# Layer 0's third scale rows carried in the spare cells of the mixer's gate units and summed by VectorE in the RWKV chain

## The chip, the cores and the metric

The kernel runs on one core of one Trainium2 chip. The metric is the device time of one execution in microseconds (us). Before the change it is 1403.44 us, the median of three runs (1399.76 to 1404.1).

## The reference

A trunk of two layers over 256 tokens of 1024 channels, all in fp32. Each layer adds a half-step FFN, a token mixer and a second half-step FFN to `x`; each of the three has a norm that is scaled and shifted by columns of `mod`, which depends on the conditioning vector `c` alone:

```python
cond = jax.nn.silu(c)
for l in range(DEPTH):
    mod = cond @ ada_w[l] + ada_b[l]                  # (1024,) @ (1024, 9216)
    sh0, sc0, gt0, sh1, sc1, gt1, sh2, sc2, gt2 = jnp.split(mod, 9, axis=-1)
    h = modulate(rms_norm(x, norm_g[l, 0]), sh0, sc0)
    x = x + (0.5 * (1 + gt0))[:, None, :] * swiglu(h, ffn_w_in[l, 0], ffn_w_out[l, 0])
    h = modulate(rms_norm(x, norm_g[l, 1]), sh1, sc1)
    x = x + (1 + gt1)[:, None, :] * token_mixer(h, ...)   # RWKV-7 and mLSTM branches, two gates
    h = modulate(rms_norm(x, norm_g[l, 2]), sh2, sc2)
    x = x + (0.5 * (1 + gt2))[:, None, :] * swiglu(h, ffn_w_in[l, 1], ffn_w_out[l, 1])
```

What the change touches is `sc2` of layer 0: columns 7168 to 8191 of `cond @ ada_w[0]`, first needed by the norm behind layer 0's mixer.

## The kernel before, in words

**Engines.** Five instruction streams are written by hand and tied by semaphores. TensorE (PE) does the matmuls, VectorE (DVE) and ScalarE (ACT) prepare and take up their results, SyncE (SP) issues the loads of weights, GpSimd (POOL) those of `ada_w`. Each stream runs in the order of the code. `Steps` (line 217) numbers an engine's instructions and lets another wait for one by name: `PE.at(l, "n")`, `DV.at(l, "x16")`.

**The weight ring.** All weights of FFN and mixer go through `ring`, 12 cells of 1024 columns. `ring_places` (line 92) gives each use its cells at build time. SP's `room` (line 527) waits on `slot_free` until PE has read what stood there before; then the loads are issued, and `landed` (line 456) is what readers wait for. In the mixer the ten projection units, the eight gate units (`U_GATES + ct`, ct 0 to 7) and the four branch units have three cells each, and follow one another round the same places: unit 3 goes where unit 0 stood, unit 4 where unit 1 stood, and so on. A gate unit fills two of its three cells (2048 of 3072 columns); the third stays empty.

**Loading a gate unit** (lines 572 to 591). Eight pieces of 128 KB. The first seven go out over three lanes, each piece behind the one before it in its lane; the eighth waits for all lanes, and its landing is the unit's. SP does nothing else meanwhile.

**Using the gate units.** Units 0 and 1 are used by two products (`pair`). The matmuls of units 2 to 7 are spread over the RWKV chain as filler: `gate_steps` (line 145) numbers 16 steps to a unit, and `GATE_PLACES` says how many stand at which place (`num` five, `n` eight, `a` eight, `b` eight, ...), beginning with step 32. So place `a` is steps 45 to 52, and its fourth step, 48, is the first that needs unit 3 (line 2178, `pe.wait_ge(*landed(l, use))`).

**The RWKV chain.** Small block products on PE, each followed by a copy, mask, transpose or add on DVE or ACT that the next product waits for: the products are named in order `n`, `p2`, `px 4`, `px 8`, `x 8`, `g32`, `x 32`, ... On DVE they are in `masked`, `flipped`, `power` and the lines from 1715 on. Between them DVE mostly waits.

**`mod`.** POOL loads `ada_w` in stages of 1 MB (line 711, two buffers `ada_stage`). DVE multiplies each row tile with its entry of `cond` and adds it to `ada_acc` (`ada_sums`, line 1077): a block of 1024 columns is 4 stages, one `tensor_scalar` and seven `scalar_tensor_tensor`, then two transposes and two reductions (`ada_turned`). PE's `ada_columns` (line 1906) turns the sums into columns. `ada_blocks` (line 159) says which blocks are done beside which FFN: beside layer 0's first FFN six of them (`gt0` to `sc2`), spread over its steps by `units_at`. At its end `ffn_down` (line 1207) puts columns 16 to 63 into `mod`. `factors` (line 1107) makes gate, shift and scale of a norm from `mod`.

Of the kernel before, what the change touches and what calls it, by code (L numbers as in the profile page):

```python
# [28 lines left out]
ALU = mybir.AluOpType  # L29
ACT = mybir.ActivationFunctionType  # L30
AXX = mybir.AxisListType.X
# [84 lines left out]

PAIRS = (("k 1", 2, 0, (2, 0), (2, 128)), ("q 1", 0, 1, (5, 128), (5, 256)), ("mk 0", 2, 0, (6, 0), (6, 128)),
# [39 lines left out]
def ada_blocks(l, half):  # L159


    if half == 0:
        return [(l, 2 * D + n * WIDE_BLOCK) for n in range(2 if l else 0, 6)]
    return [(l, 8 * D)] + [(l + 1, n * WIDE_BLOCK) for n in range(4) if l + 1 < DEPTH]
# [86 lines left out]
def trunk(nc, numbers, x_in, c_in, ada_w, ada_b, norm_g, ffn_w_in, ffn_w_out, mix_w_in, rwkv_mu, rwkv_w0,  # L251
          rwkv_w_up, rwkv_a0, rwkv_a_up, rwkv_g_up, rwkv_k_k, rwkv_k_a, rwkv_r_k, rwkv_ln_g, rwkv_ln_b,
          conv_w, conv_b, gate_b, mlstm_ln_g, branch_r, branch_m, w_out, final_g, out):
    with ExitStack() as ctx:  # L254
# [194 lines left out]
        def full_of(l, use):  # L449
            return slot_full[(l * USES + use) % FULLS]  # L450

        def t_sums_done(l, name):

            return 4 * (1 + [(None, "start"), (0, "mixer"), (0, "half 1"), (1, "mixer")].index((l, name)))
# [68 lines left out]
        def _(sp):  # L523
# [3 lines left out]
            def room(l, use):  # L527

                u, before = l * USES + use, RING[l * USES + use][1]
                if before >= 0:  # L530
                    sp.wait_ge(slot_free, before + 1)
                waited[0] = max(waited[0], before + 1)
                assert u < FULLS or waited[0] >= u - FULLS + 1, u

# [26 lines left out]
            for l in range(DEPTH):  # L561
# [10 lines left out]
                def piece(n, use, dst, source):  # L572

                    if n == PIECES - 1:
# [3 lines left out]
                        return  # L578
                    lane = n % LANES
                    if n >= LANES:  # L580
                        sp.wait_ge(lane_full[lane], 16 * in_lane[lane])
# [3 lines left out]
                for ct in range(KT):  # L585
                    use = U_GATES + ct
                    room(l, use)
                    for n in range(PIECES):
                        col, k = (C_GR, C_GM)[n % 2] + ct * P, slice(n // 2 * 2, n // 2 * 2 + 2)
                        piece(n, use, view(slot(l, use, 2048), 2, 8, P)[:, n % 2, k], win[:, k, col:col + P])  # L590
# [475 lines left out]
        def _(dv):  # L1066
# [140 lines left out]
            def ffn_down(l, half):  # L1207
# [12 lines left out]
                if half == 0:  # L1220
                    if l:
                        free(V.tensor_tensor(mod[:, 16:32], mod_next[:, 16:32], par_a[:, R_ADA + 16:R_ADA + 32],
                                             ALU.add))
                    first = 32 if l else 16
                    link(l, V.tensor_tensor(mod[:, first:64], ps[:, 7, 0:64 - first],
                                            par_a[:, R_ADA + first:R_ADA + 64], ALU.add))
                    factors(l, "half 0", 16, 24, 0.5, R_NORM + 8)
# [203 lines left out]
            for l in range(DEPTH):  # L1431
# [267 lines left out]
                def power(label):  # L1699
# [8 lines left out]
                    flipped(f"{label} turned", pt[:, 8:16], px[:, 0, 8:16])  # L1708

                def masked_mk(g):  # L1710
                    dv.wait_ge(*PE.at(l, f"kr {g}"))
                    for h in range(2):
# [9 lines left out]
                     "x 1")  # L1722
                masked(o32, "o32", 1)
                dv.wait_ge(*AC.at(l, "p2"))
                flipped("p2t", pt, px[:, 0])
                power("px 4")
                power("px 8")
                grow("x 8", px[:, 1])
                dv.wait_ge(*DV.last(l))
                flipped("x16", xt, px[:, 1])  # L1730
                masked_mk(0)
                grow("x 32", xt)
                dv.wait_ge(*DV.last(l))
                flipped("x64", pt, xt)
                for r in range(4):
                    rows, at = slice(32 * r, 32 * r + 32), 32 * (r % 2)
                    free(V.tensor_copy(xf[rows, :, at:at + 32], xt[rows, :, :]))
                masked_mk(1)
                dv.wait_ge(*PE.at(l, "xo"))
# [3 lines left out]
                                     view(pend[:, :, :].rearrange("p g c -> p (g c)"), 4, 4)[:, :, 1:3].unsqueeze(3)  # L1743
                                     .broadcast_to([P, 4, 2, 64]), ALU.mult))
                dv.wait_ge(*PE.at(l, "mrb"))
                for h in range(2):
# [3 lines left out]
                for n, bank in ((0, 1), (1, 0)):  # L1750
                    dv.wait_ge(*PE.at(l, f"uz {n}"))
                    free(V.tensor_copy(uz[:, 8 * n + 1:8 * n + 8:2, :], quad(bank)), f"uz {n}")

                def by_chunk(a):
                    return a.rearrange("p (q c) n -> p c q n", q=4)
                dv.wait_ge(*PE.at(l, "gt"))
                free(V.tensor_tensor(by_chunk(gt_s), ps[:, 2:4, 0:256].rearrange("p c (q n) -> p c q n", q=4),
                                     by_chunk(diag), ALU.add), "gt")
                dv.wait_ge(*PE.at(l, "qt"))
                for g in range(2):  # L1760
# [16 lines left out]
                head_sums(l, y_heads, 16, 64, y_squares, "r")  # L1777
                head_scaled(l, y_heads, 16, 64, "r")
                for p in range(4):
                    scratch = y_tmp[:, p % 2, :]  # L1780
# [41 lines left out]
                link(l, V.tensor_tensor(t2, m22, t1, ALU.subtract), "out t2")  # L1822
                free(V.tensor_tensor(t4, m21, t2, ALU.subtract), "out t4")
                factors(l, "mixer", 40, 48, 1.0, R_NORM + 16)
                out_weight_sums(2)
                for p in range(3):
# [41 lines left out]
        def _(pe):  # L1868
# [234 lines left out]
            for l in range(DEPTH):  # L2103
# [517 lines left out]
                for p in range(2):  # L2621
                    both, a11, a12, a22, s1, s2, s3, s4 = out_pair(p)
                    pe.wait_ge(*DV.at(l, f"out s1 {p}"))
                    seventh(both[:, 5, :], s1, t1)
                pe.wait_ge(*DV.at(l, "merge 3"))
                for p in range(3):
                    both, a11, a12, a22, s1, s2, s3, s4 = out_pair(p)
# [67 lines left out]
```

## Time and profile before

| | |
|---|---|
| median of three runs | 1403.44 us |
| the profiled execution's own time | 1401.57 us |
| its span, first to last instruction | 1399.8 us |
| mean granted TensorE clock | 0.998 |
| PE busy | 1380.5 us (99%) |
| DVE busy | 1035.5 us (74%) |
| ACT, POOL busy | 299.8 us (21%), 68.4 us (5%) |
| read from HBM | 280.10 MB |

Times of the trace count from the span's start. A line of a timeline is a run of like instructions: start, length, engine, source line, tiles and shapes, how many, and in brackets how long the engine stood idle before it and what released it. The ends of PE's lines are modelled and overlap the next start, so PE's pace is read from starts. Most of PE's instructions carry one line number, 1870, a helper's; tiles and counts tell them apart. `SPq` is SP issuing a transfer; the time is that of the issue, not of the transfer.

### The profile page before, as it was taken

The page shows a single profiled execution, that of the slowest core. Times are in us where ns is not written, and L with a number is a line of the kernel's source. Part 1 is how long each engine was busy: PE and PEld are TensorE (multiplying, and loading weights), DVE is VectorE, ACT ScalarE, POOL GpSimd, SP SyncE. Part 2 cuts the span into 40 slices and gives each one's busy share as a digit, 9 for nine tenths or more (in the row PEclk, how much of TensorE's full clock was granted, in tenths as well). Part 3 has the DMA queues.
Part 4 walks back from the last instruction along what each step waited for, and adds up shares of the span by engine and source line. Part 5 has one row for each costly group of instructions (what it writes and reads, how often), then busy time and mean ns, then how long its engine had stood idle before and what let it go on. Part 6 is the DMA issues. An engine that isn't in the chain of part 4 may idle for free.

```text
span 1399.8 us, 30879 instructions
## 1 busy us (share of the span) xinstructions
PE 1380.5 (99%) x13632; PEld 1304.0 (93%) x13632; DVE 1035.5 (74%) x1738; ACT 299.8 (21%) x580; POOL 68.4 (5%) x137
## 2 busy tenths in 40 slices
PE   7999999999999999999999999999999999999998
PEld 3999999889988999999999999988898889999998
DVE  5899889778723769987888886887883365856565
ACT  3111101452322031110031110034432302211101
POOL 5010000000000000100000000000000000000000
PEclk9999999999999999999999999999999999999999
DMA  9999785443433758887767886544434257456530
GB/s 347 329 339 324 284 313 174 140 141 104 115 75 122 240 183 276 280 298 292 244 217 248 274 283 241 174 126 143 146 96 105 72 198 241 154 184 205 202 129 31
DMA packets 218085, 283.14 MB, mean 202 GB/s; under 512 B 15272, under 2 KB 183584, under 8 KB 217952
## 3 DMA queue, kind: packets, MB, share of 16 engines
q1 hardware_dynamic: 199008, 211.12, 47.1%
q0 software_dynamic: 17952, 69.21, 14.0%
q8 instruction: 107, 1.75, 0.5%
q10 hardware_dynamic: 992, 0.85, 0.2%
q14 instruction: 26, 0.21, 0.0%
HBM read 280.10 MB, written 1.05 MB: 201 GB/s over the span
## 4 chain that ended last, share of the span: by engine, by line
PE 97%; SPq 1%; DMA 1%; issue 0%; DVE 0%; ACT 0%; ACTq 0%; DVEq 0%
PE ps L1870 96%; DMA arena<-in_ada_w_dram 1%; PE ps L1874 1%; SPq L559 0%; SPq L554 0%; PE ps L2367 0%; DVE hT L1855 0%; DVE x L1257 0%; ACT xn L718 0%; ACTq L254 0%; SPq L552 0%; SPq L551 0%; DVEq L1854 0%; ACTq L1060 0%
## 5 line engine op out<-in xcount | busy, mean ns | idle before, releaser
L1870 PE MATMUL ps<-hT,ring 128*128 128x128 f32 (+2 forms) x2384 | 373.4, 313 | 1.3 <-ACT hT L718 1.3
L1870 PEld LDWEIGHTS ps<-hT,ring 128*128 128x128 f32 (+1 forms) x2384 | 333.7, 191 | 32.3 <-issue 8.3
L1870 PE MATMUL ps<-y_both,arena 128*128 128x128 f32 x2304 | 266.6, 275 | 1.0 <-issue 1.0
L1870 PEld LDWEIGHTS ps<-y_both,arena 128*128 128x128 f32 x2304 | 261.8, 192 | 1.5 <-issue 1.5
L1870 PE MATMUL ps<-arena 32*32 32x32 f32 (+6 forms) x4368 | 203.5, 230 | 3.0 <-issue 3.0
L1870 PEld LDWEIGHTS ps<-arena 32*32 32x32 f32 (+3 forms) x4368 | 192.6, 138 | 12.1 <-issue 10.6
L1870 PE MATMUL ps<-arena,ring 128*128 128x128 f32 (+1 forms) x1344 | 190.8, 294 | 0.0
L1870 PEld LDWEIGHTS ps<-arena,ring 128*128 128x128 f32 x1344 | 175.2, 192 | 6.6
L1084 DVE SCALAR_TENSOR_TENSOR ada_acc<-ada_stage,cond,ada_acc 128x1024 f32<-128x1024 f32 (+1 forms) x119 | 149.0, 1252 | 5.5 <-DMA ada_stage<-in_ada_w_dram 1.5
L1870 PE MATMUL ps<-y_both,ring 128*128 128x128 f32 (+1 forms) x1024 | 150.8, 301 | 0.0
L1870 PEld LDWEIGHTS ps<-y_both,ring 128*128 128x128 f32 x1024 | 138.7, 192 | 6.5
L711 POOL DMA_DIRECT2D ada_stage<-in_ada_w_dram x64 | 45.7, 714 | 901.4 <-DVE ada_acc L1084 637.5
L1870 PE MATMUL ps<-hT,arena 128*128 128x128 f32 x640 | 78.0, 275 | 0.0
L1870 PEld LDWEIGHTS ps<-hT,arena 128*128 128x128 f32 x640 | 74.7, 192 | 0.0
L1313 DVE TENSOR_TENSOR arena<-ring 128x512 f32<-128x512 f32 x44 | 30.3, 690 | 47.1 <-PE ps L1870 46.9
L718 ACT ACTIVATE xn<-ps 128x128 f32<-128x128 f32 (+2 forms) x22 | 7.9, 358 | 267.6 <-PE ps L1870 267.6
L1187 DVE TENSOR_TENSOR raw<-raw,ps 128x256 f32<-128x256 f32 x40 | 16.8, 420 | 61.1 <-ACT raw L782 60.9
L774 ACT ACTIVATE raw<-ps 128x256 f32<-128x256 f32 x40 | 15.4, 386 | 189.9 <-PE ps L1870 189.9
L718 ACT ACTIVATE arena<-ps 128x512 f32<-128x512 f32 (+4 forms) x66 | 34.0, 537 | 93.6 <-PE ps L1870 83.0
L1298 DVE TENSOR_TENSOR arena<-ring 128x1024 f32<-128x1024 f32 x40 | 48.8, 1219 | 4.2 <-DMA ring<-in_ffn_w_in_dram 4.2
L1304 DVE TENSOR_TENSOR arena<-ring,arena 128x1024 f32<-128x1024 f32 x40 | 49.0, 1225 | 1.4
L1302 DVE TENSOR_TENSOR arena<-arena,ring 128x1024 f32<-128x1024 f32 x40 | 48.7, 1218 | 0.0
(316 smaller groups left out, 1389.5 us busy)
## 6 DMA issues: line engine op xcount, KB each, us to landing
ring<-in_ffn_w_in_dram SPq DMA_DIRECT2D x86, 1024.0 KB, 7.7
ada_stage<-in_ada_w_dram POOLq DMA_DIRECT2D x66, 1024.0 KB, 5.9
ring<-in_ffn_w_out_dram SPq DMA_DIRECT2D x44, 1024.0 KB, 6.8
ring<-in_mix_w_in_dram SPq DMA_DIRECT2D x128, 128.0 KB, 2.3
ring<-in_mix_w_in_dram SPq DMA_DIRECT2D x12, 1024.0 KB, 6.0
ring<-in_mix_w_in_dram SPq DMA_DIRECT2D x6, 1536.0 KB, 6.5
ring<-in_mix_w_out_dram SPq DMA_DIRECT2D x8, 1024.0 KB, 5.0
ring<-in_mix_w_in_dram SPq DMA_DIRECT2D x14, 512.0 KB, 6.6
```

The costliest lines, as they stand in the source:

```text
L711: po.dma_start(wide_stage(v), unit_rows(layer, col, h)).then_inc(ada_full[v % 2], 16)
L718: nc.scalar.activation(out_, in_, func, **kw).then_inc(*AC.step(label))
L774: nc.scalar.activation(part[:, 0, :], ps[:, bank_x, 0:256], ACT.Copy).then_inc(x_copied, 1)
L1084: V.scalar_tensor_tensor(dst, stage[:, k, :], cond[:, k0 + k:k0 + k + 1], dst, ALU.mult, ALU.add).then_inc(ada_done, 1)
L1187: free(V.tensor_tensor(part[:, 0, :], part[:, 0, :], ps[:, bank_w, 0:256], ALU.add))
L1298: V.tensor_tensor(s1, a21, a22, ALU.add).then_inc(w_summed, 1)
L1302: V.tensor_tensor(s2, s1, a11, ALU.subtract).then_inc(w_summed, 1)
L1304: V.tensor_tensor(s4, a12, s2, ALU.subtract).then_inc(w_summed, 1)
L1313: V.tensor_tensor(s1, a21, a22, ALU.add).then_inc(w_summed, 1)
L1870: return nc.tensor.matmul(out_, lhsT, rhs, start=start, stop=stop, **kw)
L1874: return nc.tensor.transpose(out_, in_, ident[0:n, 0:n])
```

## The change

Block 5 (`sc2`) is taken out of the work beside layer 0's first FFN (`ada_blocks` gives five blocks instead of six). Its 4 MB are loaded by SP instead: the 128 rows of `ada_w` that belong to gate unit ct go into that unit's third cell, as two pieces of 256 KB ahead of its eight. DVE sums them in eight instructions, `late 0` to `late 7`, placed between the steps of layer 0's RWKV chain; behind the RWKV norm it turns and reduces them, PE makes the columns behind `merge 3`, and DVE puts them into `mod`. A third cell may be overwritten only when its `late` sum is done, so `room` has a new wait; the first one is that of unit 3, for `late 0`. Layer 1 computes as before.

```diff
+LATE_COL, LATE_PIECES = 7 * D, 2
+def late_rows_before(use):
+    cells = lambda u: set(range(RING[u][0], RING[u][0] + CELLS[u]))
+    return [ct for ct in range(KT) if U_GATES + ct < use < NC + N_MIX and cells(U_GATES + ct) & cells(use)]
...
     if half == 0:
-        return [(l, 2 * D + n * WIDE_BLOCK) for n in range(2 if l else 0, 6)]
+        return [(l, 2 * D + n * WIDE_BLOCK) for n in range(2, 6) if l] or \
+            [(l, 2 * D + n * WIDE_BLOCK) for n in range(5)]
...
+        def late_rows(l, ct):
+            return slot(l, U_GATES + ct)[:, 2048:3072]
...
                 waited[0] = max(waited[0], before + 1)
+                if l == 0 and late_rows_before(use):
+                    sp.wait_ge(*DV.at(0, f"late {late_rows_before(use)[-1]}"))
...
-                    lane = n % LANES
-                    if n >= LANES:
+                    lane = min(range(LANES), key=lambda m: in_lane[m])
+                    if in_lane[lane]:
                         sp.wait_ge(lane_full[lane], 16 * in_lane[lane])
...
                 for ct in range(KT):
                     use = U_GATES + ct
                     room(l, use)
+                    for n in range(LATE_PIECES if l == 0 else 0):
+                        part = slice(n * 512, n * 512 + 512)
+                        piece(n, use, late_rows(l, ct)[:, part],
+                              ada_w[0, ct * P:ct * P + P, LATE_COL + n * 512:LATE_COL + n * 512 + 512])
...
+                def late(ct):
+                    if l:
+                        return
+                    wide = ada_acc[:, :, :].rearrange("p a b -> p (a b)")
+                    dv.wait_ge(*landed(l, U_GATES + ct))
+                    if ct:
+                        dv.wait_ge(*DV.at(l, f"late {ct - 1}"))
+                        free(V.scalar_tensor_tensor(wide, late_rows(l, ct), cond[:, ct:ct + 1], wide,
+                                                    ALU.mult, ALU.add), f"late {ct}")
+                    else:
+                        free(V.tensor_scalar(wide, late_rows(l, ct), cond[:, 0:1], None, ALU.mult), f"late {ct}")
...
                 masked(o32, "o32", 1)
+                late(0)
+                late(1)
                 dv.wait_ge(*AC.at(l, "p2"))
                 flipped("p2t", pt, px[:, 0])
                 power("px 4")
+                late(2)
                 power("px 8")
...
                 flipped("x16", xt, px[:, 1])
+                late(3)
                 masked_mk(0)
...
+                late(4)
                 masked_mk(1)
...
+                late(5)
                 dv.wait_ge(*PE.at(l, "mrb"))
...
                     free(V.tensor_copy(uz[:, 8 * n + 1:8 * n + 8:2, :], quad(bank)), f"uz {n}")
+                late(6)
...
                                      by_chunk(diag), ALU.add), "gt")
+                late(7)
                 dv.wait_ge(*PE.at(l, "qt"))
...
                 head_scaled(l, y_heads, 16, 64, "r")
+                if l == 0:
+                    for h in range(2):
+                        dv.wait_ge(*DV.last(l))
+                        link(l, V.transpose(ada_turn[:, :], ada_acc[:, h, :]))
+                        link(l, V.tensor_reduce(ada_red[:, h, :], view(ada_turn[:, :], 16, 32), AXX, ALU.add),
+                             "late columns" if h else None)
...
+                out_weight_sums(2)
+                if l == 0:
+                    dv.wait_ge(*PE.at(l, "ada late"))
+                    link(l, V.tensor_tensor(mod[:, 56:64], ps[:, 7, 0:8], par_a[:, R_ADA + 56:R_ADA + 64], ALU.add))
                 factors(l, "mixer", 40, 48, 1.0, R_NORM + 16)
-                out_weight_sums(2)
...
                 pe.wait_ge(*DV.at(l, "merge 3"))
+                if l == 0:
+                    pe.wait_ge(*DV.at(l, "late columns"))
+                    ada_columns(7, 0, 0, 2, "ada late")
```

In SP's stream the load of gate unit 3 of layer 0 read, before (`L582` a piece in a lane, `L577` the last piece; what it waits for in brackets):

```order
L582 DMA ring<-in_mix_w_in_dram 128x2x128 [waits slot_free]
L582 DMA ring<-in_mix_w_in_dram 128x2x128 x2
L582 DMA ring<-in_mix_w_in_dram 128x2x128 [waits lane_full0]
L582 DMA ring<-in_mix_w_in_dram 128x2x128 [waits lane_full1]
L582 DMA ring<-in_mix_w_in_dram 128x2x128 [waits lane_full2]
L582 DMA ring<-in_mix_w_in_dram 128x2x128 [waits lane_full0]
L577 DMA ring<-in_mix_w_in_dram 128x2x128 [waits lane_full2,lane_full1,lane_full0]
```

And the same unit in the changed kernel, where `dve_done` is the wait for `late 0`, and the lane waits of the first three pieces are met when they are reached:

```order
L597 DMA ring<-in_ada_w_dram 128x512 [waits lane_full0,dve_done,slot_free]
L597 DMA ring<-in_ada_w_dram 128x512 [waits lane_full1]
L597 DMA ring<-in_mix_w_in_dram 128x2x128 [waits lane_full2]
L597 DMA ring<-in_mix_w_in_dram 128x2x128 [waits lane_full0]
L597 DMA ring<-in_mix_w_in_dram 128x2x128 [waits lane_full1]
L597 DMA ring<-in_mix_w_in_dram 128x2x128 [waits lane_full2]
L597 DMA ring<-in_mix_w_in_dram 128x2x128 [waits lane_full0]
L597 DMA ring<-in_mix_w_in_dram 128x2x128 [waits lane_full1]
L597 DMA ring<-in_mix_w_in_dram 128x2x128 [waits lane_full2]
L592 DMA ring<-in_mix_w_in_dram 128x2x128 [waits lane_full2,lane_full1,lane_full0]
```

Seven pieces in three lanes and one behind them have become nine and one, and the first stands behind a sum on DVE. That sum stands in DVE's stream of the RWKV chain; before, this part read (from the mask `n16` to the additions of `px 8`):

```order
L1684 TENSOR_TENSOR arena<-ps,mask_n 128x2x8x32
L1693 STREAM_TRANSPOSE arena<-arena 128x512
L1721 TENSOR_TENSOR arena<-arena,spread 128x512
L1684 TENSOR_TENSOR arena<-ps,mask_n 128x2x8x32
L1693 STREAM_TRANSPOSE arena<-arena 128x512
L1705 TENSOR_TENSOR arena<-arena,ps 128x256 x2
L1693 STREAM_TRANSPOSE arena<-arena 128x256 x2
L1705 TENSOR_TENSOR arena<-arena,ps 128x256 x2
```

In the changed kernel, from the second mask (`o32`) on:

```order
L1703 TENSOR_TENSOR arena<-ps,mask_n 128x2x8x32
L1740 TENSOR_SCALAR ada_acc<-ring,cond 128x1024
L1737 SCALAR_TENSOR_TENSOR ada_acc<-ring,cond,ada_acc 128x1024
L1712 STREAM_TRANSPOSE arena<-arena 128x512
L1724 TENSOR_TENSOR arena<-arena,ps 128x256 x2
L1712 STREAM_TRANSPOSE arena<-arena 128x256 x2
L1737 SCALAR_TENSOR_TENSOR ada_acc<-ring,cond,ada_acc 128x1024
L1724 TENSOR_TENSOR arena<-arena,ps 128x256 x2
```

`late 0` and `late 1` have come between the mask `o32` and the transpose of `p2`, `late 2` between `px 4` and `px 8`.

## Rows read from the trace of the kernel before

**Rows 1.** Busy time by engine over the span, from the page.

```profile
PE 1380.5 (99%) x13632; PEld 1304.0 (93%) x13632; DVE 1035.5 (74%) x1738; ACT 299.8 (21%) x580; POOL 68.4 (5%) x137
```

**Rows 2.** Stretches: from:to, length, busy (count) by engine, granted clock, DMA share, GB/s.

```profile
37.60:171.30 133.70, 133.70 (x1164) 132.67 (x1161) 123.63 (x159) 23.82 (x55) 12.88 (x18) 1.00 0.94 323
...
369.00:447.50 78.50, 76.09 (x1946) 65.43 (x1945) 30.30 (x59) 19.93 (x36) 0.00 (x0) 1.00 0.34 88
```

**Rows 3.** The chain that ended last, in time: start, us, what.

```profile
29.06 201.71 PE ps L1870 x1740
...
400.27 1.52 issue
```

**Rows 4.** DVE's groups by line, 37.6 to 231: busy us, mean ns, idle before.

```profile
L1084 DVE SCALAR_TENSOR_TENSOR ada_acc<-ada_stage,cond,ada_acc 128x1024 f32<-128x1024 f32 x42 | 53.9, 1283 | 1.8 <-DMA ada_stage<-in_ada_w_dram 0.4
...
L1090 DVE STREAM_TRANSPOSE ada_turn<-ada_acc 128x512 f32<-128x512 f32 x12 | 8.5, 712 | 0.4
L1091 DVE TENSOR_REDUCE ada_red<-ada_turn 128x16 f32<-128x512 f32 x12 | 8.2, 686 | 0.4
...
L1081 DVE TENSOR_SCALAR ada_acc<-ada_stage,cond 128x1024 f32<-128x1024 f32 x6 | 4.5, 749 | 0.3
```

**Rows 5.** Timeline of SP, gate units 2, 3 and the start of 4.

```profile
356.82 4.72 SPq L582 DMA_DIRECT2D ring<-in_mix_w_in_dram  x7
363.51 0.37 SPq L577 DMA_DIRECT2D ring<-in_mix_w_in_dram  x1
363.93 5.88 SPq L582 DMA_DIRECT2D ring<-in_mix_w_in_dram  x7
371.56 0.37 SPq L577 DMA_DIRECT2D ring<-in_mix_w_in_dram  x1
371.97 5.66 SPq L582 DMA_DIRECT2D ring<-in_mix_w_in_dram  x7
```

**Rows 6.** Timeline of PE: column sums; gate steps of `num`, `a`, `c`; `px 4`.

```profile
37.38 0.24 PE L1870 MATMUL ps<-ada_red,spread 128*32 128x4 f32 x8
...
368.91 2.32 PE L1870 MATMUL ps<-hT,ring 128*128 128x256 f32 x10
...
378.31 3.72 PE L1870 MATMUL ps<-hT,ring 128*128 128x256 f32 x16
381.96 1.99 PE L1870 MATMUL ps<-arena 32*32 32x64 f32 x128
...
390.09 3.72 PE L1870 MATMUL ps<-hT,ring 128*128 128x256 f32 x16
```

**Rows 7.** Timeline of DVE in layer 0's RWKV chain.

```profile
375.55 0.68 DVE L1684 TENSOR_TENSOR arena<-ps,mask_n 128x512 f32<-128x512 f32 x1
379.12 0.71 DVE L1693 STREAM_TRANSPOSE arena<-arena 128x512 f32<-128x512 f32 x1 [2.88 <-ACT arena L718]
...
427.65 0.69 DVE L1757 TENSOR_TENSOR arena<-ps,arena 128x512 f32<-128x512 f32 x1 [1.83 <-PE ps L1870]
...
455.10 0.55 DVE L1782 TENSOR_SCALAR arena<-ps,par_b 128x256 f32<-128x256 f32 x1 [6.40 <-PE ps L1874]
```

**Rows 8.** Transfers by line: pieces of gate units 0 to 7, last pieces.

```profile
DMA to landing us min/median/max: 2.1/2.3/3.7
...
DMA to landing us min/median/max: 2.1/2.2/4.0
```

**Rows 9.** Transfers by line, 225 to 470: KB each, median us to landing.

```profile
ring<-in_mix_w_out_dram SPq DMA_DIRECT2D x3, 1024.0 KB, 5.0
```

**Rows 10.** Timeline of PE: transposes at the start and in layer 0's mixer.

```profile
6.47 3.50 PE L1874 MATMUL ps<-ident,xn 128*128 128x128 f32 x16 [2.36 <-POOL spread L631]
...
371.07 1.04 PE L1874 MATMUL ps<-ident,xn 128*128 128x128 f32 x8
```

**Rows 11.** Stretches at the end, columns as in Rows 2.

```profile
1389.00:1395.00 6.00, 4.95 (x43) 4.63 (x41) 4.04 (x10) 2.41 (x6) 0.00 (x0) 1.00 0.00 0
...
1395.50:1399.00 3.50, 0.00 (x0) 0.00 (x0) 0.48 (x1) 0.68 (x2) 0.00 (x0) 0.50 0.80 299
```

More of the change, by code:

```diff
@@ L1223, in ffn_down @@
                                              ALU.add))
-                    first = 32 if l else 16
-                    link(l, V.tensor_tensor(mod[:, first:64], ps[:, 7, 0:64 - first],
-                                            par_a[:, R_ADA + first:R_ADA + 64], ALU.add))
+                    first, end = (32, 64) if l else (16, 56)
+                    link(l, V.tensor_tensor(mod[:, first:end], ps[:, 7, 0:end - first],
+                                            par_a[:, R_ADA + first:R_ADA + end], ALU.add))
                     factors(l, "half 0", 16, 24, 0.5, R_NORM + 8)
```

## The prediction

> **What bounds the kernel now.** I read the page's busy times first, then a table of stretches, then the chain that ended last, then the timelines of PE, DVE and SP round the places that the change touches. PE is busy for 1380.5 of 1399.8 us [rows 1]. The table of stretches shows what that means where work is taken away: in the up steps of layer 0's first FFN (37.6 to 171.3) PE is busy for 133.70 of 133.70 us and its weight loads for 132.67, while DVE is busy for 123.63 and the DMA engines are 94% busy [rows 2]. DVE and DMA are nearly full there, but neither is late: the chain runs over PE alone from 29.06 for 201.71 us [rows 3]. In the RWKV chain, where work is put, PE has 2.41 us free of 78.50 and DVE more than half (30.30 busy), and DMA stands at 34% [rows 2]; the largest gap of PE there, 1.52 us at 400.27, waits for nothing that the profile shows [rows 3]. So PE bounds both places, and a change counts only by the time that it makes PE stand.
>
> **What is taken out.** One block beside the first FFN is one sum of 0.749, seven of 1.283, two transposes of 0.712 and two reductions of 0.686 us [rows 4]: 0.75 + 8.98 + 1.42 + 1.37 = 12.5 us of DVE, with 4 MB of loads and four of POOL's issues. PE covers all of it [rows 2, 3], so I count it at nothing. If PE had been waiting for DVE inside that stretch, it would be worth up to 12.5 us; that is a rival below.
>
> **What is put in, DVE.** `late 0` and `late 1` (0.75 + 1.28 = 2.03 us) stand before a transpose for which DVE now waits 2.88 us; `late 6` (1.28) before a wait of 1.83, the tightest [rows 4, 7]. The other five stand before longer waits than that. Turning and reducing, 2 x 0.712 + 2 x 0.686 = 2.8 us, stands before a wait of 6.40 [rows 4, 7]. All of it is hidden, as long as the rows of its unit have landed; if one of the waits closed, the chain would move by what is left over, under 1.3 us each. `out_weight_sums(2)` comes earlier and `factors` later by as much; PE waits for neither in the trace.
>
> **What is put in, PE.** Four small products, eight instructions of the kind that took 0.24 us [rows 6]: +0.2 us, on the path.
>
> **What is moved, SP.** This is the term that decides. SP's load of gate unit 3 overwrites the cells of unit 0. Before, it began at 363.93, right behind the last issue of unit 2 at 363.51, and its own last piece was issued at 371.56 [rows 5] and landed 2.2 us later [rows 8], at about 373.8. PE first needs it at step 48. Place `a` begins with step 45 at 378.31 and its eight steps end at 381.96, 0.456 each [rows 6]; step 48 is due at 379.7. The unit was 5.9 us early.
>
> Now SP must wait for `late 0`. DVE gets to it behind the mask at 375.55 + 0.68 = 376.23 [rows 7], which itself depends on PE's product `n`; it takes 0.75 [rows 4], and with 0.1 for the signal (an estimate) SP starts at 377.1, 13.2 us later than before. Behind the waiting piece stand all later pieces of SP: units 4 to 7 and the branch weights.
>
> How long does a unit take now? Before, first issue to landing: 371.56 + 2.2 − 363.93 = 9.8 us. Nearest below: the two extra pieces fill the third round of the three lanes, which held one piece and now holds three, and cost nothing: 9.8. Nearest above: they go at the unit's own pace, 1024 KB in 371.97 − 363.93 = 8.04 us [rows 5], so 512 KB add 4.0: 13.8. My value: a piece of 256 KB lands in about 2.7, on the line between 2.3 for 128 KB and 5.0 for 1024 KB [rows 8, 9], 0.4 more; two more issues of 0.4 in the last round [rows 5], 0.8; and 0.5 since pieces in company land later than 2.3, up to 3.7 [rows 8]. That is 11.5 us.
>
> So unit 3 lands at 377.1 + 11.5 = 388.6, and PE stands from 379.7 for 8.9 us. Bounds: 7.2 with 9.8; 11.2 with 13.8, and then unit 2, issued from 356.82 [rows 5] and due at 368.91 [rows 6], lands at 370.6 and costs 1.7 more: 12.9. Nothing takes the stall back, since PE has no gap behind it that a wait made.
>
> The later units don't add to it. Unit 4 starts behind unit 3's last issue, at 388.6 − 2.2 + 0.4 = 386.8, and lands at 398.3. Its first step, 64, is the fourth of place `c`, which began at 390.09 [rows 6]: due at 391.5 before, and 8.9 later now, at 400.4, so it is 2.1 us early. Units 5 to 7 wait for `late 2` to `late 4`, which move with the chain.
>
> For one piece of 256 KB the Trainium skill has a rule: on the page "DMA: Bandwidth & Descriptors", section "Anatomy of one DMA — SWDGE (gpsimd) path", of transfers that POOL issues: one takes about 2.0 us plus its bytes at 436 GB/s, so 2.6 us. By that, an estimate, a unit is three rounds (2.6, 2.3, 2.3), 0.8 between the lanes and a last 2.3, or 10.3 us, and the stall 7.7 instead of 8.9. The trace agrees with it for 128 KB alone (2.3), and shows pieces in company at up to 3.7 [rows 8], so I keep 11.5.
>
> **The clock.** In the only long run of PE behind an idle start, 16 transposes took 3.50 us, 0.22 each; later eight take 1.04, of which 0.3 is the modelled tail, 0.11 each from start to start [rows 10]. The first is the pace of the lower level, 1.2 GHz, the second of 2.4 GHz. At the end the granted clock is 1.00 while PE works, and 0.50 from 1395.50, with no matmul left [rows 11]. So after some 9 us without a matmul I expect the lower level, and a loss of half of 3.50 us: +1.7. Bounds: 0 if the clock stays up, 3.5 if the lower level lasts twice as long. The Trainium skill says the same of waits for a transfer: on "TensorE: Matmul & The Clock Gate", section "HAM oscillation — how this bites in real kernels": a PE that waited for the next slice begins it at the lower clock. By that rule the term is +1.7, without it 0; no row of this trace has such a wait in mid-kernel.
>
> **The sum.** 8.9 + 1.7 + 0.2 = +10.8 us against the profiled execution's own 1401.57 (a span of 1399.8 and 1.8 around it): 1412.4. The median of the runs shown, 1403.44, lies 1.9 above that execution, so I predict 1403.4 + 10.8 = 1414.2, rounded to 1414. The own range of this case: low, 7.2 + 0 + 0.2, less the 1.5 of the gap at 400.27 if that closes, is +5.9, so 1409; high, 12.9 + 3.5 + 0.2 = +16.6, so 1420.
>
> **The rivals.**
> First, the loader falls behind for good: a unit takes 13.8 us or more, unit 2 is late as well, and unit 4 too. For it: SP does one unit at a time, and units 2 to 5 followed each other without a pause [rows 5]. Against: DMA has two thirds of its time free there [rows 2]. Time: +12.9 + 3.5 + 0.2, 1420, and more if the clock falls twice.
> Second, no stall: the load of unit 3 is hidden after all, because `late 0` runs before DVE's wait for `n`, or the unit lands in under 3 us. Nothing in the rows speaks for it; against it stand DVE's order and the 9.8 us of a unit. Time: 1403.4 + 0.2, 1404.
> Third, on the other side, faster: DVE and DMA in the first FFN (92% and 94% [rows 2]) hold PE back in a way that PE's busy time hides, and the relief of 12.5 us counts. It decides if PE's pace there is set by DVE; with the stall above it gives 1403.4 − 12.5 + 10.8 = 1402, no change, and only with no stall too, 1391. Against: weight loads are busy 132.67 of 133.70, so no wait is hidden between the matmuls.
> Fourth, the change doesn't do what it says: DVE's waits close one after another because rows land late, so that the sums lie on the chain. `late 7` needs unit 7, which waits for `late 4`. Eight sums of 1.28 less the waits cost under 4 us; on top of the stall, 1418.
>
> **How the numbers follow.** Forecast 70%; loader behind 10%; no stall 8%; sums on the chain 6%; relief counts 6%, half of it within 0.3% and half faster. About 0.3%, 4 us, is what a measurement of this kernel can tell from no change. Slower: the forecast, the first and the fourth, 86% and 1% for stalls that come out small: 87%. Same: 9%. Faster: 4%. The range of 8 in 10 is the forecast's own with the fourth and most of the first: 1407 to 1420, the lower end stretched by 2 us because the runs before spread over 4.3 us.
>
> **What would show it.** In the profile of the changed kernel: PE's idle time in layer 0's RWKV chain rises from 2.4 to some 11 us, nearly all of it in one gap inside place `a`, released by the landing of a piece into `ring`; SP issues unit 3 not before 377, right behind `late 0`; the granted clock is 0.50 for a while behind the gap; the first FFN takes PE as long as before; DVE's sums `late 0` to `late 7` lie in what was idle. The prediction is wrong if unit 3 is issued before `late 0` or lands before PE gets to step 48, if the gap stands at another unit, or if PE's pace in the first FFN has changed.

## The result: 1414.05 us, 0.92% slower

The changed kernel takes 1414.05 us, the median of five runs (1411.84 to 1418.65), against 1401.86 us (1399.76 to 1404.1) for the kernel before in the same comparison: a ratio of 1.0092, 95% interval 1.0078 to 1.0106 (the two medians alone give 1.0087). The profiled execution took 1411.84 us with a span of 1410.1 us, 10.3 above the span of before.

| | before | after |
|---|---|---|
| median | 1401.86 us | 1414.05 us |
| profiled execution, its span | 1401.57, 1399.8 us | 1411.84, 1410.1 us |
| mean granted TensorE clock | 0.998 | 0.995 |
| PE busy | 1380.5 us | 1382.3 us |
| DVE busy | 1035.5 us | 1035.7 us |

The page's groups of instructions name the loss in one row (line, engine, operation, tiles, count; busy us, mean ns of one; idle before it and what ended most of that):

```profile
L1920 PE MATMUL ps<-hT,ring 128*128 128x128 f32 (+2 forms) x2384 | 375.4, 314 | 10.7 <-DMA ring<-in_mix_w_in_dram 9.4
```

Of 10.7 us that PE stood ahead of matmuls on the ring, 9.4 are one kind of wait, for a transfer of the mixer's weights. PE's timeline in layer 0's RWKV chain shows that it is one gap inside place `a`, behind six steps, which answers to the unbroken `x16` at 378.31 in [rows 6]:

```profile
377.90 1.56 PE L1920 MATMUL ps<-hT,ring 128*128 128x256 f32 x6
388.87 4.08 PE L1920 MATMUL ps<-hT,ring 128*128 128x256 f32 x10 [9.40 <-DMA ring<-in_mix_w_in_dram]
392.87 1.99 PE L1920 MATMUL ps<-arena 32*32 32x64 f32 x128
```

The chain of waits of the changed kernel goes through it (start, us, what); in [rows 3] it stayed on PE here:

```profile
375.82 0.67 DVE ada_acc L1740
...
376.55 0.34 SPq L597
...
377.41 4.81 DMA ring<-in_mix_w_in_dram
...
382.24 2.22 DMA ring<-in_mix_w_in_dram
...
384.48 2.12 DMA ring<-in_mix_w_in_dram
...
386.67 2.15 DMA ring<-in_mix_w_in_dram
...
388.87 6.00 PE ps L1920 x138
```

`ada_acc L1740` is `late 0`. As it ends, SP issues unit 3; each piece is followed back to the one before it in its lane; the last lands, and PE goes on. SP's timeline shows the same from its side, with unit 3 issued 11 us behind the last piece of unit 2, where in [rows 5] 0.05 us lay between them:

```profile
365.22 0.37 SPq L592 DMA_DIRECT2D ring<-in_mix_w_in_dram  x1
376.55 0.82 SPq L597 DMA_DIRECT2D ring<-in_ada_w_dram  x2
377.41 7.43 SPq L597 DMA_DIRECT2D ring<-in_mix_w_in_dram  x7
386.67 0.37 SPq L592 DMA_DIRECT2D ring<-in_mix_w_in_dram  x1
```

The table of stretches (columns as in [rows 2]) has the relief that was not felt, and the lower clock within and behind the gap:

```profile
37.60:171.30 133.70, 133.70 (x1162) 132.67 (x1162) 116.24 (x151) 23.99 (x55) 11.46 (x16) 1.00 0.90 307
...
384.00:388.50 4.50, 0.00 (x0) 0.00 (x0) 0.00 (x0) 0.00 (x0) 0.00 (x0) 0.50 0.52 123
388.50:392.00 3.50, 3.13 (x7) 2.52 (x8) 0.00 (x0) 0.00 (x0) 0.00 (x0) 0.50 0.72 222
```

In this stretch of the first FFN DVE has 7.39 us less to do than in [rows 2], and PE takes 133.70 of 133.70 us as before. Behind the gap PE runs at 0.50, the level of 1.2 GHz, until about 392.

The account of one execution against the other: place `a` took 392.87 − 377.90 = 14.97 us instead of 381.96 − 378.31 = 3.65 [rows 6], +11.3. It began 0.4 earlier, half of which stood already at the first FFN's start, and the gap of 1.52 at 400.27 [rows 3] was 0.91, −0.6. That makes +10.3, the difference of the spans; what is left are terms of a few tenths that cancel, the columns (0.25 us, below) among them.

### The profile page after: what moved, and what is told of

It reads as the page before. It is cut to its first block, busy times and chain, and to the rows that moved or that the text cites. A ratio compares the mean times of both kernels' runs of the same rounds, so it can differ in the third digit from the quotient of the medians.

```text
span 1410.1 us, 30936 instructions
## 1 busy us (share of the span) xinstructions
PE 1382.3 (98%) x13640; PEld 1305.1 (93%) x13640; DVE 1035.7 (73%) x1739; ACT 300.1 (21%) x580; POOL 65.7 (5%) x133
## 4 chain that ended last, share of the span: by engine, by line
PE 97%; DMA 1%; DVE 0%; issue 0%; POOL 0%; ACT 0%; SPq 0%; ACTq 0%; POOLq 0%; DVEq 0%
PE ps L1920 96%; PE ps L1924 1%; DMA ring<-in_mix_w_in_dram 1%; PE ps L2417 0%; DVE hT L1905 0%; POOL ada_stage L654 0%; DVE arena L1703 0%; ACT xn L737 0%; ACT hT L737 0%; DVE x L1276 0%; POOL spread L650 0%; SPq L597 0%; DVE arena L1712 0%; DVE ada_acc L1740 0%; ACT x L737 0%
## 5 line engine op out<-in xcount | busy, mean ns | idle before, releaser
L1920 PE MATMUL ps<-hT,ring 128*128 128x128 f32 (+2 forms) x2384 | 375.4, 314 | 10.7 <-DMA ring<-in_mix_w_in_dram 9.4
L1103 DVE SCALAR_TENSOR_TENSOR ada_acc<-ada_stage,cond,ada_acc 128x1024 f32<-128x1024 f32 (+1 forms) x112 | 139.9, 1249 | 4.9 <-DMA ada_stage<-in_ada_w_dram 1.1
L1317 DVE TENSOR_TENSOR arena<-ring 128x1024 f32<-128x1024 f32 x40 | 48.8, 1219 | 5.8 <-DMA ring<-in_ffn_w_in_dram 5.7
L1318 DVE TENSOR_TENSOR arena<-ring 128x1024 f32<-128x1024 f32 x40 | 48.7, 1217 | 0.0
```

Of the source, the lines that this page charges most:

```text
L1103: V.scalar_tensor_tensor(dst, stage[:, k, :], cond[:, k0 + k:k0 + k + 1], dst, ALU.mult, ALU.add).then_inc(ada_done, 1)
L1317: V.tensor_tensor(s1, a21, a22, ALU.add).then_inc(w_summed, 1)
L1318: V.tensor_tensor(s3, a11, a21, ALU.subtract).then_inc(w_summed, 1)
L1920: return nc.tensor.matmul(out_, lhsT, rhs, start=start, stop=stop, **kw)
```

## The experiments

Theory: the time is the wait of SP for `late 0`, which makes unit 3 land behind PE's need of it, and a lower clock behind it. Rivals: the 4 MB of extra pieces cost by themselves, the sums cost by themselves, or the work in the first FFN was worth something and hides part of the loss. Each experiment takes one of these apart; a ratio is against the kernel before in its own comparison.

**`late 0` ahead of the gate's sums.** The sum is moved in DVE's order from behind the mask `o32` to behind `pair_sums("gates 0")`, so that SP's wait is over when it comes to it; the definition of `late` moves up with it.

```diff
                 pair_sums("gates 0")
+                late(0)
...
                 masked(o32, "o32", 1)
-                late(0)
                 late(1)
```

> The changed kernel with one line moved: late 0 stands behind the weight sums of gates 0, where VectorE waits 1.0 us and unit 0 landed some 11 us earlier; all loads, the other seven sums and all waits are as in the change. Theory (SP's wait for late 0 makes unit 3 late): unit 3 is issued right behind unit 2, at about 365.6, lands near 378 and PE doesn't stand; late 1 still frees unit 4 in time. The 9.4 us gap and the lower clock behind it go: 1402 to 1403 us, within 0.3% of before. Rival 1 (the 4 MB more in the mixer's loads make the units late): the gap stays, 1411 or more. Rival 2 (the sums lengthen VectorE's part of the chain): 1410 or more.

Measured: 1405.15 us, ratio 1.0024 (1.0011 to 1.0036). SP's and PE's timelines:

```profile
367.91 0.37 SPq L592 DMA_DIRECT2D ring<-in_mix_w_in_dram  x1
368.39 0.88 SPq L597 DMA_DIRECT2D ring<-in_ada_w_dram  x2
```

```profile
371.86 2.42 PE L1920 MATMUL ps<-hT,ring 128*128 128x256 f32 x10 [0.33 <-DMA ring<-in_mix_w_in_dram]
...
381.36 3.72 PE L1920 MATMUL ps<-hT,ring 128*128 128x256 f32 x16
...
405.25 0.97 PE L1920 MATMUL ps<-arena 64*64 64x128 f32 x25 [1.69 <-issue]
406.15 5.41 PE L1920 MATMUL ps<-hT,ring 128*128 128x256 f32 x16
```

Place `a` (at 381.36) is whole again, and 9 of the 12 us are gone by the order of one instruction. But 3.3 us are left where 0 to 1 was expected: a miss, which the runs below follow up. Unit 2 comes 0.33 us late, and the sixteen steps at 406.15 take 5.41 us instead of 3.72.

**The wait alone.** The kernel before, with SP held at unit 3 until `o32` is done; no pieces, no sums, six blocks.

```diff
+                if l == 0 and use == U_GATES + 3:
+                    sp.wait_ge(*DV.at(0, "o32"))
```

> The kernel before with one wait more: SP waits for the mask o32 (done at 376.2) before it loads gate unit 3 of layer 0; no bytes, no sums and no products are added. Theory: unit 3 starts at 376.4 instead of 363.9, lands 9.8 us later at 386.2, PE stands 6.5 to 7 us from 379.7, and the lower clock behind it costs 1.7: +8.5 us, about 1410.4 us. Rival (bytes or sums are what costs): no more than 1403.

Measured: 1409.94 us, ratio 1.0056 (1.0041 to 1.0071), 0.5 below the 1410.4 that was expected. The parts differ more: the stall is 5.94 us instead of 6.5 to 7, and what the lower clock costs is 2.8 instead of 1.7 (the ten steps take 4.63 us, where 2.42 is the upper clock's time, and the 128 products behind them 2.61 instead of 1.99). PE's timeline, then the chain from SP's first issue of unit 3:

```profile
378.22 1.56 PE L1872 MATMUL ps<-hT,ring 128*128 128x256 f32 x6
385.71 4.63 PE L1872 MATMUL ps<-hT,ring 128*128 128x256 f32 x10 [5.94 <-DMA ring<-in_mix_w_in_dram]
```

```profile
376.21 2.21 DMA ring<-in_mix_w_in_dram
...
378.44 2.82 DMA ring<-in_mix_w_in_dram
...
381.27 2.17 DMA ring<-in_mix_w_in_dram
...
383.47 2.20 DMA ring<-in_mix_w_in_dram
```

The wait makes a gap by itself, and a unit without late pieces takes 385.71 − 376.21 = 9.5 us. With them it took 388.87 − 376.55 = 12.3: the two pieces add 2.8. The chains show where: in the changed kernel the first gate piece, issued behind two pieces of 256 KB, landed after 4.81 us; here the first landed after 2.21.

**The block left out.** The kernel before without its sixth block beside the first FFN; the columns of `sc2` get the bias alone, so this kernel leaves out the product for them.

```diff
-        return [(l, 2 * D + n * WIDE_BLOCK) for n in range(2 if l else 0, 6)]
+        return [(l, 2 * D + n * WIDE_BLOCK) for n in (range(2, 6) if l else range(5))]
...
```

> The kernel before without the sixth block beside layer 0's first FFN, so without 4 MB of loads, eight sums and four turns; the scale of layer 0's third norm is left without its product with c. Theory (PE covers that work): within 1 us of before, PE as long in the first FFN as before. Rival (the relief counts): down to 12.5 us faster, 1389 us.

Measured: 1402.18 us, ratio 0.9998 (0.9988 to 1.0009). What the change takes off is worth nothing that can be measured there, by the interval 1.7 us at most.

**The bytes alone, and the sums alone.** The first is the kernel before with the two extra pieces in each gate unit of layer 0, spread over the lanes as in the changed kernel. The second is the kernel before with the eight sums and the turns, over resident rows of `x`, and no extra load or wait.

```diff
...
+                    for n in range(2 if l == 0 else 0):
+                        piece(n, use, slot(l, use)[:, 2048 + n * 512:2560 + n * 512],
+                              ada_w[0, ct * P:ct * P + P, 7 * D + n * 512:7 * D + n * 512 + 512])
```

```diff
...
+                        free(V.scalar_tensor_tensor(wide, x[:, :, :].rearrange("p a b -> p (a b)")[:, 0:1024], cond[:, ct:ct + 1], wide,
+                                                    ALU.mult, ALU.add), f"late {ct}")
...
```

> Before, with the two extra pieces of 256 KB in each of layer 0's gate units, by the same lanes, and nothing else: nobody sums them, nobody waits for them, all six blocks beside the first FFN remain. My theory, that the cost is the wait and the bytes alone are nearly hidden: 1402 to 1404; unit 2 arrives up to 0.5 us late and the clock may fall once behind a short gap. The rival, that the loader falls behind by its bytes alone: 1405 or more, with PE waiting for a transfer at two units or more. What the kernel with `late 0` early has left over before (about 3.3 us) is shown here if it comes from the bytes.

> Before, with the eight sums in VectorE's RWKV chain at the places where the change puts them and the two turns behind it, over rows that are long resident; no extra load, no wait of the loader, all six blocks beside the first FFN remain. The output is not changed by the sums here, since the vector unit's result is not used. My theory, that DVE's waits hide them: 1401 to 1403, no change. The rival, that the sums lie on the chain: 1404 to 1406, with PE's waits for DVE longer in the RWKV chain.

Measured: the bytes 1404.27 us, ratio 1.0020 (1.0008 to 1.0032); the sums 1402.31 us, ratio 1.0000 (0.9992 to 1.0009). The sums are free. The bytes are not: 2.8 us by the ratio (1.1 to 4.5), 1.5 by the medians (1402.77 before), about what `late 0` early had left over. The eight runs lie apart: three, the profiled one among them, took 1406.7 to 1407.7, five 1403.3 to 1404.3. PE's waits with the bytes alone, from its timeline:

```profile
394.94 2.43 PE L1873 MATMUL ps<-hT,ring 128*128 128x256 f32 x10 [0.20 <-DMA ring<-in_mix_w_in_dram]
405.52 0.97 PE L1873 MATMUL ps<-arena 64*64 64x128 f32 x25 [1.71 <-issue]
409.50 2.65 PE L1873 MATMUL ps<-hT,ring 128*128 128x256 f32 x10 [0.25 <-DMA ring<-in_mix_w_in_dram]
```

The wait at 409.50 is for unit 5, at step 80, the fourth of place `e`. The kernel before took that step at 402.69 + 3 × 0.456 = 404.06:

```profile
402.69 3.72 PE L1870 MATMUL ps<-hT,ring 128*128 128x256 f32 x16
```

SP's timeline with the bytes alone (unit 4, then unit 5), and the chain of waits:

```profile
380.88 0.90 SPq L582 DMA_DIRECT2D ring<-in_ada_w_dram  x2
...
392.05 0.37 SPq L577 DMA_DIRECT2D ring<-in_mix_w_in_dram  x1
392.51 2.01 SPq L582 DMA_DIRECT2D ring<-in_ada_w_dram  x2
```

```profile
405.60 3.85 DMA ring<-in_mix_w_in_dram
...
409.50 2.65 PE ps L1873 x10
```

From unit 2 on SP issues unit behind unit, 0.1 us apart, where the kernel before still had pauses of 3.4 and 4.3 us ahead of units 6 and 7. Unit 5 takes 409.50 − 392.51 = 17.0 us and lands as PE comes to it. PE was 3.0 us behind the kernel before at place `num`, 2.7 of that from the start-up (last section), and 5.4 at step 80: so the bytes cost this execution some 2.5 us by a loader without slack, the first rival of the prediction in a mild form. The granted clock was 0.50 from 406.70 to 410.00, behind the gap of 1.71, but at the upper clock PE would have waited for unit 5 that much longer. With `late 0` early unit 5's last piece, issued at 405.13, landed in 2.2 us, ahead of PE, and there the loss at the same place, 1.7 of 5.41 us, is the lower clock's. How much of the timed 2.8 us is each, and what makes the gap that "issue" stands for, is not settled.

**A narrower wait.** The changed kernel with the gate pieces of a unit first and without a wait; only the two late pieces behind them wait for the `late` sum whose rows they overwrite, and they land on a semaphore of their own.

```diff
-                if l == 0 and late_rows_before(use):
+                if l == 0 and use >= U_BRANCH and late_rows_before(use):
...
+                    if l == 0:
+                        if late_rows_before(use):
+                            sp.wait_ge(*DV.at(0, f"late {late_rows_before(use)[-1]}"))
...
+                            sp.dma_start(late_rows(l, ct)[:, part],
+                                         ada_w[0, ct * P:ct * P + P, LATE_COL + n * 512:LATE_COL + n * 512 + 512])\
+                              .then_inc(late_full, 16)
...
-                    dv.wait_ge(*landed(l, U_GATES + ct))
+                    dv.wait_ge(late_full, 32 * (ct + 1))
```

> The changed kernel with the gate pieces of each unit issued first; only the two late pieces, issued behind them and counted by a semaphore of their own, wait for the sum of the rows that they overwrite (the ones three units earlier; their cells are not those of the gate pieces). My theory, that the cost is unit 3 standing behind `late 0`: unit 3 is issued from 364 and lands at about 374, before PE comes to it at 379.7, unit 4 is issued from about 377.5 and lands by 388, before 391.5; no gap in place `a`; 1402 to 1404. The rival, that the extra bytes or the sums cost by themselves: 1405 or more, as with `late 0` early. A relief of the first FFN that counted would show as a time below 1400; I do not expect it.

Measured: 1403.85 us, ratio 1.0007 (0.9998 to 1.0016). SP's timeline, and PE's at place `a`:

```profile
363.60 0.94 SPq L614 DMA_DIRECT2D ring<-in_ada_w_dram  x2
364.63 6.94 SPq L598 DMA_DIRECT2D ring<-in_mix_w_in_dram  x7
373.42 0.37 SPq L593 DMA_DIRECT2D ring<-in_mix_w_in_dram  x1
376.64 0.82 SPq L614 DMA_DIRECT2D ring<-in_ada_w_dram  x2
```

```profile
378.02 3.72 PE L1927 MATMUL ps<-hT,ring 128*128 128x256 f32 x16
```

The gate pieces of unit 3 go out from 364.63; only the rows of `ada_w` (376.64) wait for `late 0`; place `a` is whole, and the same work is done at no measurable cost (by the interval, −0.3 to 2.2 us). It is not faster than the kernel before either, since the block that it took away cost nothing.

**The changed kernel again, and its gap filled.** Two more comparisons time the changed kernel; beside one of them, and in two others, PE gets unused products ahead of its wait for unit 3, to see what the clock is worth: 40 of 128 columns (twice), 10 of 512 columns (once).

```diff
+                        if l == 0 and s == 48:
+                            pe.wait_ge(*DV.at(l, "num read"))
+                            for n in range(40):
+                                mm(ps[:, 7, 0:P], hT[:, n % 8, 0:P], hT[:, n % 8, P:T])
```

> The changed kernel once more, beside the three below. My theory (unit 3 waits for `late 0`): 1414, with the same gap of 9 to 9.5 us ahead of the tenth product of place `a` in a new execution, and the lower clock behind it again, since both follow from the order of the work. If the lower clock behind the gap was an accident of one execution, it is missing here, and the profiled execution is some 1.7 us shorter against its gap.

> The changed kernel beside the kernel above. My theory: 1414, granted clock 0.992 to 0.996 in every execution (against 0.998 or 0.999 with the products), unit 3 landing 11 to 12.5 us behind its first issue.

> The changed kernel with 40 products of 128 x 128 (80 instructions, 8.9 us, results unused) that PE does at step 48 ahead of its wait for unit 3. Theory (the wait is 9.4 us and the lower clock behind it costs 1.7 more): PE has work nearly to the end of the wait, the clock stays at the upper level, 1.7 us faster than the change, some 1412.3 us against 1414. Rival (the clock costs nothing here): the same time as the change or 0.5 us more.

> The kernel with 40 unused products ahead of unit 3's wait once more, now beside the changed kernel on the same chip. My theory, that the lower clock behind the wait costs about 1.7 us at every execution: 1412.3, 1.7 below the changed kernel of this comparison, if unit 3 lands as early as there. The rival, that the products only move the cost (unit 3 landed at about 390.4 in the first run with them, 1.6 later than in the changed kernel): within 0.5 us of the changed kernel, and unit 3 lands late again, over 13 us behind its first issue.

> The gap ahead of unit 3 filled once more with unused products, now 10 of 512 columns in place of 40 of 128: about the same 9 us of PE in a quarter of the instructions. In both runs with 40 products one load of instructions was in flight while unit 3's last piece was, and that piece landed 3.5 us behind its issue instead of 2.2. If that load made it late: here the last piece lands in 2.2 again, PE takes step 48 at about 388.8 at the higher clock, and the time is 1.7 below the changed kernel, 1412. The rival, that a busy PE itself makes the piece late or that the clock's loss comes back elsewhere: 3.5 us to landing again, or 1414 with the piece in time.

Measured: the changed kernel 1413.95 us, ratio 1.0091 (1.0074 to 1.0108), and 1413.58 us, 1.0088 (1.0073 to 1.0104), with gaps of 8.65 and 9.23 us at the same step. Filled: 1413.73 us, 1.0080 (1.0065 to 1.0095); again 1414.66 us, 1.0088 (1.0075 to 1.0101); with wide products 1411.59 us, 1.0068 (1.0054 to 1.0082). PE's timeline with 40 products in the second run of it, then with the wide ones:

```profile
379.54 9.09 PE L1920 MATMUL ps<-hT 128*128 128x128 f32 x80
390.26 2.43 PE L1920 MATMUL ps<-hT,ring 128*128 128x256 f32 x10 [1.63 <-DMA ring<-in_mix_w_in_dram]
```

```profile
381.61 8.75 PE L1920 MATMUL ps<-hT 128*128 128x512 f32 x20
392.01 2.42 PE L1920 MATMUL ps<-hT,ring 128*128 128x256 f32 x10 [1.66 <-DMA ring<-in_mix_w_in_dram]
```

The ten steps behind the wait take 2.42 us where they took 4.08: the clock stays up, and the 1.66 that the clock costs there is shown. Hardly any of it is gained (place `a` took 14.4 to 15.0 us in the three executions of the changed kernel, 14.2 to 14.5 in the three with products), since unit 3 landed later: its last piece was in flight for 2.2 us in all three executions of the changed kernel, and for 3.5 in all three with products, as the chains of the two show:

```profile
386.68 3.54 DMA ring<-in_mix_w_in_dram
```

```profile
388.51 3.46 DMA ring<-in_mix_w_in_dram
```

In both executions with 40 products one load of instructions ran while that piece was in flight; the wide products were to take it away, and did (no such load while the piece was in flight), but the piece still took 3.46 us. So that load is not the cause, and what is stays open. The time of the wide form is 0.2% below that of the changed kernel, with intervals that overlap; two runs of the narrow form show no gain.

## Why the prediction came out, step by step

- **PE bounds both places: right.** Taking 12.5 us of DVE out of the first FFN, 7.39 of them in the stretch of [rows 2], left PE's 133.70 us there as they were, and the block left out gave 0.9998.
- **DVE's sums are hidden: right.** Alone they gave 1.0000. The tightest wait, 1.83 ahead of the `gt` step [rows 7], is 0.64 behind `late 6` in DVE's timeline of the changed kernel:

```profile
435.54 1.27 DVE L1737 SCALAR_TENSOR_TENSOR ada_acc<-ring,cond,ada_acc 128x1024 f32<-128x1024 f32 x1
437.45 0.69 DVE L1797 TENSOR_TENSOR arena<-ps,arena 128x512 f32<-128x512 f32 x1 [0.64 <-PE ps L1920]
```

- **PE's columns, +0.2: right in size.** Eight products, 0.25 us:

```profile
490.35 0.25 PE L1920 MATMUL ps<-ada_red,spread 128*32 128x8 f32 x8
```

- **SP starts unit 3 behind `late 0`: right.** 376.55 where 377.1 was forecast; the whole chain ran 0.4 earlier. The 0.1 for the signal, which no row gave, was 0.06 (376.49 to 376.55 in the chain).
- **A unit takes 11.5 us: too short; it took 12.3.** The part that was mis-sized is what the late pieces add: 1.7 forecast, 2.8 measured (12.3 against 9.5 with the wait alone; the base, put at 9.8, was 0.3 too long). A piece of 256 KB was not the error. The transfers of 376 to 388 give 2.9 us for it against the 2.7 that was used (tiles, KB each, median us to landing):

```profile
ring<-in_ada_w_dram SPq DMA_DIRECT2D x4, 256.0 KB, 2.9
ring<-in_mix_w_in_dram SPq DMA_DIRECT2D x8, 128.0 KB, 2.3
```

  The error was the company: 0.5 had been set aside for pieces that share the DMA engines, and the one gate piece issued behind both late ones took 4.81, 2.5 above the median of 2.3. The prediction's estimate by the Trainium skill, page "DMA: Bandwidth & Descriptors", section "Anatomy of one DMA — SWDGE (gpsimd) path", 10.3 for the unit, was 2.0 short; the estimate's 2.6 us for one 256 KB piece stands against 2.9 measured here, so that here too it is pieces in company that the sum missed.
- **The stall, 8.9: it was 9.4** (8.65 to 9.4 in three executions). The longer unit made it 0.8 more; SP's earlier start took little off, since step 48 came 0.4 earlier too.
- **The clock, +1.7: right in size at its place.** 4.08 against 2.42 for the same ten steps is 1.66, and the granted clock was 0.50 from within the wait until behind it, which agrees with the Trainium skill, page "TensorE: Matmul & The Clock Gate", section "HAM oscillation — how this bites in real kernels". The size is one of several: the same ten steps took 3.92 and 4.29 us in the other two executions of the changed kernel, and with the wait alone the lower clock cost 2.8 behind a shorter stall. (The row behind the forecast was read a little high: eight transposes from 371.07 to the next start at 372.04 are 0.12 each, not 0.11, a loss of 1.6.) The step missed that the clock can fall elsewhere too: in the second profile of the changed kernel it fell once more behind a gap of 1.50 in PE's timeline:

```profile
412.90 1.53 PE L1920 MATMUL ps<-arena 64*64 64x128 f32 x25 [1.50 <-issue]
414.36 4.80 PE L1920 MATMUL ps<-hT,ring 128*128 128x256 f32 x16
```

  In the stretch 413.30 to 416.50 the granted clock was 0.50. The sixteen steps took 4.80 us instead of 3.72.
- **The later units don't add: right.** No other wait for a gate unit stands in the chain; 9.4 of the 10.7 us idle in that group are the one gap.
- **The extra bytes cost nothing beside unit 3: wrong.** The forecast took the lengthened units only as part of unit 3's stall, or, as a rival, as a loader that falls behind for good. With no wait at all they cost 2.8 us (1.1 to 4.5). In the changed kernel they make unit 3 land 2.8 later; that this is the same number is chance, since with the bytes alone PE doesn't wait for unit 3 at all. A second cost is not seen in its profiled execution, whose account above closes without one: with PE held back by the stall, unit 5 landed at 411.9, ahead of its step at 414.4.
- **The sum and its base.** +10.8 was forecast over one execution, and the two profiled executions differ by 10.3. Over medians the difference is 12.2. The forecast stood on 1403.44; with five runs the median before is 1401.86, 1.6 lower, and the sum was 1.4 short of 12.2: the two errors cancel, so that the median came within 0.2 us of 1414.2 is luck. The parts that were measured alone, 0.56% for the wait, 0.20% for the bytes and 0.00% for the sums, add up to 0.76% of the 0.88 to 0.92%. The rest is within what their intervals leave open, and the parts need not add: the late pieces lengthen a unit that PE waits for in one kernel and not in the other.

## What to carry to other kernels

Room that is free in a buffer is not free in time: data put into a spare cell ties that buffer's next load to whoever reads the data, and everything that shares the load's queue and semaphore waits along. When such data is added, load what is needed first without the new wait, put the added pieces behind it on a semaphore of their own, or place the reader as early as its data allows; here the first took the 12 us down to no measurable cost, the second to 3.3. And take work off an engine only where its lateness is seen by the engine that bounds the stage: 12.5 us of VectorE in a stage where TensorE never waits were worth nothing.

## What the hardware showed beyond that

- **The same place, another gap.** Ahead of the products at 401.79 of the kernel before PE stands 1.52 us for nothing that the profile shows [rows 3]. In the other kernels without unused products that gap was between 0.72 (the narrower wait) and 1.71 (the bytes alone), in the three with them there was none at this place, and behind the longer ones the clock was at 0.50 in three profiles (1.69, 1.71 and 1.50 us) but not in that of the kernel before (1.52). What ends it is open.
- **A lower clock in the start-up.** In the profiles of `late 0` early and of the bytes alone the granted clock was 0.50 from about 24.4 to 31, ahead of all that these kernels change; in the first of them:

```profile
24.40:31.20 6.80, 6.02 (x14) 4.88 (x15) 6.48 (x11) 1.58 (x3) 1.91 (x5) 0.50 1.05 383
```

  The sixteen products there took 6.67 and 6.61 us where the kernel before took 3.75, and the products behind them began at 31.78 and 31.74 instead of 29.06: 2.7 us. None of the other eleven profiled executions shows it. What these kernels change comes later, so it is not put down to their edits. Their costs are read from the timed runs; those show only a mean clock (0.995 or 0.996 in the three longest runs of the bytes alone), so that a part of the 2.8 us may be this.
- **A piece lands later when PE is busy?** 2.2 us with PE idle, 3.5 with unused products, three times each; the load of instructions is ruled out as the cause. A busy PE is not enough for it: in the kernel before, with PE at work, the last pieces of units 2, 3 and 4 landed in 2.2, 2.1 and 2.2 us, and that of unit 5 in 4.0. What makes a piece late stays open.
